# Product-key lookup: one pass of sixteen for choices 2 to 4, and another order of the row gathers

**Profile.** How to read it: one execution, slowest core, us unless ns; L and a number is a source line. 1 busy time by engine, 2 the same in 40 slices (tenths; PEclk the granted TensorE clock), 3 DMA queues, 4 the chain that set the end, 5 groups by cost and what they waited for, 6 DMA issues and landing times. The chain is left out here.

```text
span 647.8 us, 9112 instructions; the slowest of 8 cores (631.3 to 647.8 us)
## 1 busy us (share of the span) xinstructions
PE 461.2 (71%) x3432; PEld 290.4 (45%) x3432; DVE 338.0 (52%) x899; ACT 154.7 (24%) x294; POOL 244.5 (38%) x219
## 2 busy tenths in 40 slices
PE   3697899798899899987999888805530516534545
PEld 1365677377787678665766545502100101000111
DVE  3855646248665966552443312464936576333441
ACT  3444422045135313545231121201102010000000
POOL 0531552023513541311140000271772738886760
PEclk9797999899899899998999999957765758566777
DMA  8630692708010801084021299698798949999994
GB/s 252 211 81 19 217 277 81 254 6 284 11 67 10 284 2 67 25 298 198 1 76 57 70 335 281 228 315 307 234 317 273 358 180 315 329 340 311 332 356 176
DMA packets 30587, 126.86 MB, mean 196 GB/s; under 512 B 4392, under 2 KB 5160, under 8 KB 26832
## 3 DMA queue, kind: packets, MB, share of 16 engines
q0 software_dynamic: 18432, 67.12, 30.8%
q1 hardware_dynamic: 12112, 59.16, 28.1%
HBM read 125.98 MB, written 0.28 MB: 195 GB/s over the span
## 5 line engine op out<-in xcount | busy, mean ns | idle before, releaser
L97 POOL TENSOR_TENSOR w_lo<-late,w_hi 128x1024 fp32r<-128x1024 f32 x24 | 57.0, 2382 | 177.0 <-ACT w_hi L91 161.4
L1590 POOL DMA_INDIRECT query_w<-in_down,pf_index x57 | 63.9, 1121 | 98.1 <-DVE pf_rest L1806 48.2
L1663 PE MATMUL ps<-out_w,pf_spread 128*64 128x512 f32 x160 | 53.9, 819 | 65.7 <-DVE pf_spread L1849 44.3
L1838 DVE SCALAR_TENSOR_TENSOR pf_product<-query_w,pf_h_rows 128x1024 f32<-128x1024 f32 x57 | 68.8, 1234 | 48.7 <-issue 24.9
L53 PE MATMUL ps<-h_lo,w_hi 128*128 128x512 f32 x160 | 73.5, 460 | 14.3 <-ACT mb_x L633 6.4
L55 PE MATMUL ps<-h_hi,w_hi 128*128 128x512 f32 x160 | 64.7, 404 | 0.0
L54 PE MATMUL ps<-h_hi,w_lo 128*128 128x512 f32 x160 | 64.6, 404 | 0.0
L1663 PE MATMUL ps<-pf_up_rest,pf_spread 128*64 128x512 f32 x96 | 31.3, 786 | 42.6 <-DVE pf_spread L1849 21.0
L1663 PEld LDWEIGHTS ps<-out_w,pf_spread 128*64 128x64 f32 x160 | 13.2, 181 | 105.5 <-issue 56.0
L1595 POOL DMA_INDIRECT out_w<-in_up,pf_index x40 | 41.4, 1034 | 10.8 <-issue 10.5
L53 PEld LDWEIGHTS ps<-h_lo,w_hi 128*128 128x128 f32 x160 | 31.2, 195 | 28.3 <-issue 20.3
(11 more groups left out here) (281 smaller groups left out, 859.2 us busy)
## 6 DMA issues: line engine op xcount, KB each, us to landing
late<-in_w_small SPq DMA_DIRECT2D x18, 1024.0 KB, 6.6
late<-in_w_kv SPq DMA_DIRECT2D x24, 512.0 KB, 10.1
late<-in_w_proj SPq DMA_DIRECT2D x3, 2048.0 KB, 9.5
out_w<-in_w_out SPq DMA_DIRECT2D x2, 2048.0 KB, 12.5
query_w<-in_w_query SPq DMA_DIRECT2D x2, 2048.0 KB, 22.8
late<-in_w_query SPq DMA_DIRECT2D x2, 2048.0 KB, 15.6
mb_x<-in_xT SPq DMA_DIRECT2D x4, 512.0 KB, 8.1
late<-rows_dram SPq DMA_DIRECT2D x6, 256.0 KB, 10.1
```

Source lines behind the costliest of these rows:

```text
L97: pool.tensor_tensor(self.part(self.lo, m), self.part(self.raw, m), self.part(self.hi, m).bitcast(F32), ALU.subtract).then_inc(self.lo_mad ...
L1590: pool.indirect_dma_start(down_slot(n), None, down_dram, rows(n)).then_inc(down_in[n % DOWN_RING], 16)
L1663: ins = pe.matmul(ps[halves[half], bank, part], x, weights[:, columns[half]][:, part], start=first, stop=last)
L1838: dve.scalar_tensor_tensor(out=product[:, n % 2, :], in0=down_slot(n), scalar=1.0, in1=h_rows[:], op0=ALU.mult, op1=ALU.mult, accum_out=do ...
```

**Starting point.**

- median of 3 runs: 648.43 us (647.84 to 652.02)
- profiled execution's own time: 649.64 us
- its span, slowest core (1): 647.8 us; the cores lie between 631.3 and 647.8 us
- busy over the span: PE 71%, DVE 52%, POOL 38%, ACT 24%
- DMA over the span: 126.86 MB, mean 196 GB/s
- q0 (the gathers): 18432 packets, 67.12 MB
- granted TensorE clock, core 1: 0.858

**Task.**

```python
q = (xt @ w_query).reshape(PEER_BLOCK, PEER_HEADS, PEER_QDIM)
s1 = jnp.einsum('phd,hkd->phk', q[..., :PEER_HALF], keys_1).astype(jnp.float32)
s2 = jnp.einsum('phd,hkd->phk', q[..., PEER_HALF:], keys_2).astype(jnp.float32)
v1, i1 = lax.top_k(s1, PEER_TOPK)      # 16 of 128
v2, i2 = lax.top_k(s2, PEER_TOPK)
cand = (v1[..., :, None] + v2[..., None, :]).reshape(PEER_BLOCK, PEER_HEADS, PEER_TOPK * PEER_TOPK)
cand_idx = (i1[..., :, None] * PEER_NKEYS + i2[..., None, :]).reshape(PEER_BLOCK, PEER_HEADS, PEER_TOPK * PEER_TOPK)
top_s, pos = lax.top_k(cand, PEER_TOPK)
expert_idx = jnp.take_along_axis(cand_idx, pos, axis=-1)
gate = jax.nn.softmax(top_s, axis=-1)
u = expert_down[expert_idx]            # 16384 x 1024 f32
act = jax.nn.gelu(jnp.einsum('pd,phkd->phk', xt, u).astype(jnp.float32), approximate=False)
vv = expert_up[expert_idx]             # 16384 x 1024 f32
return jnp.einsum('phk,phkd->pd', (gate * act).astype(xt.dtype), vv)
```

**Modification.** Three things change. Choices 1 to 3 (counted from 0) use a new function, `choose_later`, that finds all sixteen best sums of the 16 x 16 candidates and turns all sixteen positions into indices in one pass; choice 0 stays as it was. The order of the gathers is given by `ups_by(n)`, the number of up gathers issued by the time that down gather n is: none up to down 7, 4 from down 8, 13 from down 12, then three behind the downs, growing from down 44 on to twelve behind at the last. The last choice stands before dot 28 and not before dot 24.

```diff
@@ -1458,11 +1458,18 @@
     PAIRS = HEADS // 2
     SLOTS = PAIRS * TOP
     DOWN_RING, UP_RING = 9, 13
-    LAG = 6
     G = 4
     EIGHT = TOP // 2
-
-    CHOOSE_AT = {1: G, 2: 4 * G, 3: 6 * G}
+    LAG, LAST_LAG, GROWS = 3, UP_RING - 1, 11 * G
+
+    def ups_by(n):
+        if n < DOWN_RING - 1:
+            return 0
+        if n < UP_RING:
+            return G if n < UP_RING - 1 else UP_RING
+        return max(UP_RING, n + 1 - LAG - (LAST_LAG - LAG) * max(0, n - GROWS) // (SLOTS - 1 - GROWS))
+
+    CHOOSE_AT = {1: G, 2: 4 * G, 3: 7 * G}
     with ExitStack() as ctx:
         def sb(name, shape, dt=F32):
             return ctx.enter_context(nc.sbuf_tensor(f"pf_{name}", shape, dt))
@@ -1541,6 +1548,9 @@
         dve_done = Steps(sem("dve_done"), ["max1", "at1", "few", "cmax1", "cat1"] + rows_of_eight(1)
                          + ["drop", "max2", "at2", "cand", "cdrop", "cmax2", "cat2", "minus"] + rows_of_eight(2)
                          + ["total", "inverse", "gate"])
+        dve_later = Steps(sem("dve_later"), ["max1", "at1", "drop", "max2", "at2", "cand", "cmax1", "cat1", "cdrop", "cmax2", "cat2", "minus",
+                                             "place_f", "row", "col", "pos_f", "hot", "pick", "index_f", "both", "index", "total",
+                                             "inverse", "gate"])
         down_in = [sem(f"down_in{n}") for n in range(DOWN_RING)]
         up_in = [sem(f"up_in{n}") for n in range(UP_RING)]
         dotted = sem("dotted")
@@ -1578,21 +1588,24 @@
         def _(pool):
 
             rows = lambda n: bass.IndirectOffsetOnAxis(ap=index[:, n // TOP, n % TOP:n % TOP + 1], axis=0)
-            for n in range(SLOTS + LAG):
+            m = 0
+            for n in range(SLOTS + 1):
                 if n < SLOTS:
                     if n == 0:
 
                         pool.wait_ge(asked.sem, asked.after("rows", 1))
-                    if n % EIGHT == 0:
-                        pool.wait_ge(dve_done.sem, dve_done.after(f"index{1 + n // EIGHT % 2}", n // TOP))
+                    if n < TOP and n % EIGHT == 0:
+                        pool.wait_ge(dve_done.sem, dve_done.after(f"index{1 + n // EIGHT}"))
+                    elif n % TOP == 0:
+                        pool.wait_ge(dve_later.sem, dve_later.after("index", n // TOP - 1))
                     if n >= DOWN_RING:
                         pool.wait_ge(dotted, n - DOWN_RING + 1)
                     pool.indirect_dma_start(down_slot(n), None, down_dram, rows(n)).then_inc(down_in[n % DOWN_RING], 16)
-                m = n - LAG
-                if m >= 0:
+                while m < (ups_by(n) if n < SLOTS else SLOTS):
                     if m >= UP_RING:
                         pool.wait_ge(up_used, m - UP_RING + 1)
                     pool.indirect_dma_start(up_slot(m), None, up_dram, rows(m)).then_inc(up_in[m % UP_RING], 16)
+                    m += 1
 
         @block.scalar
         def _(act):
@@ -1622,12 +1635,18 @@
 
             def scores(p):
                 act.wait_ge(scored, p + 1)
-                act.wait_ge(dve_done.sem, dve_done.after("drop", p - 1))
+                if p > 1:
+                    act.wait_ge(dve_later.sem, dve_later.after("drop", p - 2))
+                elif p:
+                    act.wait_ge(dve_done.sem, dve_done.after("drop"))
                 act.wait_ge(inverted, 1)
                 act.activation(s[:], ps[:, SCORE:SCORE + 2, 0:KEYS], ACT.Copy, scale=rms[:]).then_inc(act_done.sem, 1)
 
             def exps(p):
-                act.wait_ge(dve_done.sem, dve_done.after("minus", p))
+                if p:
+                    act.wait_ge(dve_later.sem, dve_later.after("minus", p - 1))
+                else:
+                    act.wait_ge(dve_done.sem, dve_done.after("minus"))
                 act.activation(e[:], e[:], ACT.Exp).then_inc(act_done.sem, 1)
             queries(0)
             scores(0)
@@ -1849,7 +1868,69 @@
                 dve.tensor_tensor(spread[:, g % 2, :, :], place_of[:].unsqueeze(1).to_broadcast([P, G, OWN]),
                                   coef[:, at].unsqueeze(2).to_broadcast([P, G, OWN]), ALU.mult).then_inc(weighed.sem, 1)
 
+            def choose_later(p):
+                made = dve_later.sem
+
+                def own(name):
+                    dve.wait_ge(made, dve_later.after(name, p - 1))
+                    dve.sem_inc(passed, 1)
+
+                def each(made_by):
+                    for m in (0, 1):
+                        ins = made_by(m)
+                    ins.then_inc(made, 1)
+
+                dve.wait_ge(act_done.sem, act_done.after("s", p))
+                dve.sem_inc(passed, 1)
+                each(lambda m: dve.max(best[:, m, first], s[:, m, :]))
+                own("max1")
+                each(lambda m: dve.max_index(place[:, m, first], best[:, m, first], s[:, m, :]))
+                each(lambda m: dve.match_replace(rest[:, m, :], best[:, m, first], s[:, m, :], -3.0e38))
+                own("drop")
+                each(lambda m: dve.max(best[:, m, second], rest[:, m, :]))
+                own("max2")
+                each(lambda m: dve.max_index(place[:, m, second], best[:, m, second], rest[:, m, :]))
+                dve.tensor_tensor(cand[:], best[:, 0, :].unsqueeze(2).to_broadcast([P, TOP, TOP]),
+                                  best[:, 1, :].unsqueeze(1).to_broadcast([P, TOP, TOP]), ALU.add).then_inc(made, 1)
+                own("cand")
+                flat = cand[:].rearrange("p a b -> p (a b)")
+                dve.max(top[:, first], flat).then_inc(made, 1)
+                own("cmax1")
+                dve.max_index(pos[:, first], top[:, first], flat).then_inc(made, 1)
+                dve.match_replace(cand_rest[:], top[:, first], flat, -3.0e38).then_inc(made, 1)
+                own("cdrop")
+                dve.max(top[:, second], cand_rest[:]).then_inc(made, 1)
+                own("cmax2")
+                dve.max_index(pos[:, second], top[:, second], cand_rest[:]).then_inc(made, 1)
+                dve.tensor_tensor(e[:], top[:], top[:, 0:1].to_broadcast([P, TOP]), ALU.subtract).then_inc(made, 1)
+                own("cat2")
+                dve.tensor_copy(place_f[:], place[:]).then_inc(made, 1)
+                dve.tensor_scalar(pos_part[:, 0, :], pos[:], TOP.bit_length() - 1, None, ALU.logical_shift_right).then_inc(made, 1)
+                dve.tensor_scalar(pos_part[:, 1, :], pos[:], TOP - 1, None, ALU.bitwise_and).then_inc(made, 1)
+                own("col")
+                dve.tensor_copy(pos_f[:], pos_part[:]).then_inc(made, 1)
+                own("pos_f")
+                among = [P, 2, TOP, TOP]
+                dve.tensor_tensor(hot[:], pos_f[:].unsqueeze(3).to_broadcast(among),
+                                  iota[:].unsqueeze(1).unsqueeze(1).to_broadcast(among), ALU.is_equal).then_inc(made, 1)
+                own("hot")
+                dve.tensor_tensor(hot[:], hot[:], place_f[:].unsqueeze(2).to_broadcast(among), ALU.mult).then_inc(made, 1)
+                own("pick")
+                dve.tensor_reduce(index_f[:], hot[:], AX.X, ALU.add).then_inc(made, 1)
+                own("index_f")
+                dve.scalar_tensor_tensor(out=index_f[:, 0], in0=index_f[:, 0], scalar=float(KEYS), in1=index_f[:, 1], op0=ALU.mult,
+                                         op1=ALU.add).then_inc(made, 1)
+                own("both")
+                dve.tensor_copy(index[:, p], index_f[:, 0]).then_inc(made, 1)
+                dve.wait_ge(act_done.sem, act_done.after("exp", p))
+                dve.tensor_reduce(total[:], e[:], AX.X, ALU.add).then_inc(made, 1)
+                own("total")
+                dve.reciprocal(total[:], total[:]).then_inc(made, 1)
+                own("inverse")
+                dve.tensor_scalar(gate[:, p, :], e[:], total[:], None, ALU.mult).then_inc(made, 1)
+
             dve_done.open(dve)
+            dve_later.open(dve)
             dve_made.open(dve)
             weighed.open(dve)
             dve.memset(eps[:], EPS).then_inc(eps_made, 1)
@@ -1882,7 +1963,7 @@
             for n in range(SLOTS):
                 for p in range(1, PAIRS):
                     if n == CHOOSE_AT[p]:
-                        choose(p)
+                        choose_later(p)
                 dot(n)
                 if n % G == G - 1 and n >= G:
                     weigh(n // G - 1)
```

**Effect.** New time over old: 0.9872, so faster.

The kernel takes 643.11 us (median of 4 runs) against 650.22 us before on the same chip: a ratio of 0.9872, 95% interval 0.9828 to 0.9916, that is 1.3% or about 8 us faster.

The account below looks back on a forecast made before the run. The prediction took the kernel to be bound by the gathers, with DMA engines idle after each choice. From 648.4 us it took 13 for covered idle time and 3 at the end, added 3 for memory rate: 635.4 us, range 626 to 645.

Parts of the forecast that it names:

- the longer queue of gathers: At choices 1 to 3, more gathers issued ahead of GpSimd's stop cover 13 of 16 us of idle DMA time.
- the shorter choice: In choices 1 to 3, the single pass shortens each by an estimated 2 us, counted within the 13 us cover.
- its strongest way to a slower kernel: VectorE's short operations stall while GpSimd issues gathers; each choice about 7 us longer, ending about 654 us; chance of slower 0.06.
- at the end only the last up row's products stand behind the DMA: At the kernel's end, only these products, not eight rows' 9.3 us of matmuls, follow the DMA; about 3 us saved.
- the memory rate falls: During the gathers, all cores ask for memory without pauses, so the rate falls a little, costing 3 us.

**Why the prediction was right in its direction and wrong in where the time came from.**

The forecast was 635 us from 648.4, 13 us or 2% faster; measured were 643.1 against 650.2 us, 1.3% faster with an interval of 0.8 to 1.7%. The time lies in the forecast range of 626 to 645 us and the direction holds. The gain is smaller by 5 us, and the terms of the sum were wrong, so the direction was in part luck: the longer queue of gathers, on which the forecast put most of its gain, gave nothing that the runs can show by itself, and the shorter choice, which it named as a part of 2 us, gave most.

**The main cause.** Cores 1 and 3 set the time before, and on them the last gathered packet now lands 214.2 us after the first gather and not 223.8 us, 9.6 us earlier. The single pass makes more than half of that: with it alone the packet lands 5.6 us earlier, and added to the new order it makes 5.4 us (219.6 to 214.2 us). In time the single pass alone gave a ratio of 0.9920 (5.2 us), and put on top of the new order 0.9872 / 0.9941 = 0.9930 (4.5 us). The second part is the growth of the distance to twelve rows at the end: added to the kernel before it gave 0.9964 (2.3 us, interval 0.3 to 4.4 us). These two make 0.9920 x 0.9964 = 0.9884, against 0.9872 measured for the whole. What the earlier ups and the last choice at row 28 add is not resolved: with the new order against the growth alone the ratio is 0.9941 / 0.9964 = 0.9977 (1.5 us, and some 3 us to either side by the two intervals). Row 28 was not run by itself.

**Step: more gathers queued ahead of a choice cover the DMA's idle time, and with the shorter choice save 13 of 16 us.** Wrong in size and in what does it. This part of the change, all but the growth, is worth 0.9872 / 0.9964 = 0.9908, some 6 us of the 13, and most of that is the shorter choice. With only the earlier ups and the distance of three, six more gathers stood in the queue ahead of choice 1, and the last packet on cores 1 and 3 landed at 224.2 us against 223.8 us.

- On the cores that set the time, the choice got longer with the issues. With 7 us more of issues choice 1 took 30.8 us in place of 23.8 us on core 1, and GpSimd then stood still for 13.2 us, as before (13.4 us). The forecast named this stretch of 7 us as its strongest way to a slower kernel; it happened, for choice 1 alone.
- The mean share of 16 DMA engines is not what the end waits for. With the earlier ups the idle share of core 1 up to its last issue did fall, from 21 to 12 us, and none of it was time at the end. At the end of one run down rows landed 2.5 us apart while the share was 0.06 to 0.09, with one packet in flight at a time, the work of one engine of sixteen. An idle share need not be time at the end when one engine is behind the others; that this is why the 9 us were lost is not shown. In the kernel before, core 1 had 21 us of idle share between its first gather and its last issue (0.10 of 211 us), core 6 had 4 us, and their stages differ by 9 us, not by 17. The Trainium skill, page "DMA: Bandwidth & Descriptors", section "Why a DMA increments its semaphore by 16 and not by 1", says that the DMA engines of one transfer finish independently and that only the full sixteen means that all has landed; the landings at a share of 0.06 agree.

**Step: the single pass is 2 us shorter per choice, as a part of that cover.** The size was right (11.2 against 13.4 us where nothing delays it) and its weight was not: alone, it shortened the three pauses of GpSimd from 35.6 to 29.8 us in sum on core 1, and the kernel by 5.2 us, so nearly all of three times 2 us arrived. With the new order beside it the pauses at choices 1 and 2 are 11.6 and 6.2 us. On cores 4 to 7 the shorter choice changed nothing (stage 217.5 against 217.0 us). It works through the slowest cores alone.

**Step: at the end only the last up row's products stand behind the DMA in place of eight rows' matmuls, for 3 us.** The time agrees within its interval (2.3 us, 0.3 to 4.4 us, with the growth added to the kernel before), the account of it doesn't. The forecast set the 9.3 us of matmuls behind the last down row's landing against the end of the DMA. But seven up gathers (not six) were issued behind that row, and they landed during these matmuls. Behind the last packet stood 2.6 us in the mean of the cores, and 1.6 us stand there after, so the end itself gave 1.0 us; the rest of the 2.3 us is not resolved. The old distance was nearly balanced: with four up gathers behind the last down row 6.2 us stand behind the last packet, and this is most of why the earlier ups with the distance of three, but without the growth, are slower than before (1.0068, 4.4 us). It is also a reason why taking the growth out of the changed kernel costs 6 us and adding it to the old one gives only 2.3 us.

**Step: the memory rate falls, for 3 us back.** It did not. Core 6 moved 330 GB/s from 456 to 600 us before and after:

```profile
456.00:600.00 144.00, 63.52 (x172) 14.04 (x172) 76.60 (x203) 6.90 (x17) 103.43 (x98) 0.67 1.00 330
```

```profile
456.00:600.00 144.00, 64.33 (x180) 16.50 (x176) 77.43 (x189) 8.18 (x18) 106.26 (x92) 0.68 1.00 330
```

**What the sum left out: another core takes over.** It was made for core 1, the slowest before. Cores 1 and 3 did gain 12.0 and 8.9 us in this stage, near the 13 us of the forecast. But cores 4 to 7 gained 1.6 us: GpSimd pauses there too (up to 8.4 us before), but the queue covers it, with a DMA share of 0.98 from the first gather to the last issue. In the profiled execution after, the slowest core is core 6, whose gathers begin at 420.8 us, 2.2 us later than on any core of the execution before: 420.8 + 215.5 + 4.0 = 640.3 us. In 43 further executions of the kernel before, core 1 or 3 is the slowest in 42, and the slowest of the other six lies only 6 to 7 us below it in the median. So whatever is won on cores 1 and 3 alone counts for about that much.

**What to carry to other kernels.**

Before taking the idle share of one core as time to be won, lay all cores side by side: here two cores of eight set the time, and the others set a floor 6 to 7 us below it. Look whether a serial piece runs at its own speed while more is issued ahead of it; here it got longer by as much as the issues, the shorter piece helped, and the longer queue alone didn't. At the end of a stream, measure what stands behind the last transfer, not behind the last transfer of one kind: here the two were 2.6 and 9.3 us.

**What the runs showed of the hardware that was not expected.**

The delay of the choices is tied to cores, not to the program. In every run with choices 1 to 3, cores 4 to 7 took 13.3 to 13.8 us for a choice in two passes and 11.0 to 11.3 us for one in a single pass, while GpSimd issued through most of it; cores 1 and 3 took 18.3 to 31.2 us, cores 0 and 2 changed from one to the other. It is not VectorE's alone. In the kernel before, ScalarE starts its copy of the last head pair's projected queries 31.2 us after the first gather on cores 1 and 3, 27 to 30 us on cores 0 and 2, and 10.5 to 11.7 us on cores 4 to 7, and with choices 1 to 3 left out core 1's matmuls for them still ran one by one, with 1.6 to 2.8 us between them. VectorE's waits stand in front of small instructions, here of core 1 after and of core 1 before (VectorE's timeline):

```profile
435.04 0.43 DVE L1897 MAX8 pf_top<-pf_cand 128x8 f32<-128x256 f32 x1 [6.32 <-remote]
```

```profile
435.02 0.24 DVE L1769 CAST pf_pos_f<-pf_pos_part 128x16 f32<-128x16 uint32 x1 [2.59 <-remote]
437.93 0.33 DVE L1776 TENSOR_TENSOR pf_hot<-pf_hot,pf_place_f 128x128 f32<-128x128 f32 x1 [1.89 <-remote]
```

"Remote" says that the profile shows no releaser. The Trainium skill, page "SBUF — State Buffer", section "Who interferes with whom", says that VectorE and GpSimd share one pair of ports as an exclusive lock, and that an instruction with one input outside the two-port modes does not contend. These rows do not look like that: the longest wait of them, 6.32 us, is before a MAX8 with one input, TensorE and ScalarE are late on the same cores, and cores 4 to 7 show no such wait in the same program. What delays the first die's cores stays open; nothing was run on it.

One DMA engine's worth of work stays behind the others at the end of the gathers. In the kernel with choices 1 to 3 left out, core 7 has a share of 0.35, 0.09 and 0.06 in three stretches of 5 us while rows still land, with one packet in flight at nearly all times in the last two. Which engine it is and why the profile doesn't show.
